# The last expert pair's scatter in front of the overflow test, one signal for each bank, and earlier reads of the overflow count

## The edit

TensorE runs `last_scatter` in front of the read of the count and the overflow blocks instead of behind them, and signals after each of the four banks, not after each half of the tokens; VectorE's statistics wait for each bank. VectorE and ScalarE read the count before they start on pair 15; their tests stay where they were. Inside an overflow block VectorE gets one more wait.

```diff
 def scatter(b):
-                        take(e, ("acc", q, n), bank=2 * q + n, by=(s_fin, q + 1))
+                        take(e, ("acc", q, n), bank=2 * q + n, by=(s_fin, 2 * q + n + 1))
 def last_scatter(b):
     for q in range(2):
         for n in range(2):
             ...
                     ins = e.matmul(ps[2 * q + n][:, :], ...)
-                ins.then_inc(s_fin)
+                    ins.then_inc(s_fin)
 # TensorE
         for p in range(NE // 2):
             pair(p, Eb[p % 2], p + 1 < NE // 2)
             ledger(p)
+        e.wait_ge(*emptied(("sgt", NE // 2 - 1)))
+        last_scatter(NE // 2 - 1)
         e.wait_ge(s_ovi, 2)
         n_ov = e.value_load(ovi[0:1, 16:17], min_val=0, max_val=NOV)
         with ExitStack() as more:
             ...
-        e.wait_ge(*emptied(("sgt", NE // 2 - 1)))
-        last_scatter(NE // 2 - 1)
 # VectorE; ScalarE has the same move of the read, in front of sigmoid(b, 0)
         for b in range(NE // 2):
+            if b == NE // 2 - 1:
+                e.wait_ge(s_ovi, 2)
+                n_ov = e.value_load(ovi[0:1, 16:17], min_val=0, max_val=NOV)
             gates(b)
             ...
-        e.wait_ge(s_ovi, 2)
-        n_ov = e.value_load(ovi[0:1, 16:17], min_val=0, max_val=NOV)
 # VectorE, in an overflow block
                 expert_out(b)
+                e.wait_ge(s_scat, b)
 # VectorE, layer norm
         for n in range(2):
-            e.wait_ge(s_fin, n + 1)
             for i in range(2):
+                e.wait_ge(s_fin, 2 * n + i + 1)
                 at = tail(e.bn_stats(bst[n][:, i, :], accs[n][i][:, :]))
```

## The program it belongs to

```python
def moe_ffn(y, router_w, router_b, w_gate, b_gate, w_up, b_up, w_down, b_down):
    logits = (yf @ router_w + router_b).astype(jnp.float32)
    top_val, top_idx = lax.top_k(logits, TOP_K)
    gates = jax.nn.softmax(top_val, axis=-1)
    ...
    def expert_block(args):
        xb, e = args
        gt = jnp.minimum(xb @ w_gate[e] + b_gate[e], SWIGLU_LIMIT)
        up = jnp.clip(xb @ w_up[e] + b_up[e], -SWIGLU_LIMIT, SWIGLU_LIMIT)
        hdn = gt * jax.nn.sigmoid(SWIGLU_ALPHA * gt) * (up + 1.0)
        return hdn @ w_down[e] + b_down[e]
    ...
    contrib = ys[dest] * gates.reshape(-1)[order][:, None]
    return jax.ops.segment_sum(contrib, tok, num_segments=n_tok)

# second_block, its last two lines
    ffn = moe_ffn(x, ...)
    x = layer_norm(DEEPNORM_ALPHA * x + ffn, ln2_g, ln2_b)
```

## Baseline

| | |
|---|---|
| Time, median of 3 runs | 2199.19 us (2197.61 to 2202.82) |
| Profiled execution | 2198.84 us, span 2197.2 us |
| Mean granted clock of TensorE | 0.984 |
| TensorE matmul busy | 2080.6 us, 95% of the span |
| VectorE, ScalarE busy | 845.2 us (38%), 585.0 us (27%) |
| Share of the 16 DMA engines by the weights' queue | 68.0% |
| Memory traffic over the span | 269 GB/s |

### One profiled run, no edit

How to read it: one execution, slowest core, us unless ns; L and a number is a source line. 1 busy time by engine, 2 the same in 40 slices (tenths; PEclk the granted TensorE clock), 3 DMA queues, 4 the chain that set the end, 5 groups by cost and what they waited for, 6 DMA issues and landing times.

```text
span 2197.2 us, 27385 instructions
## 1 busy us (share of the span) xinstructions
PE 2080.6 (95%) x11614; PEld 1389.7 (63%) x11614; DVE 845.2 (38%) x1566; ACT 585.0 (27%) x1002; POOL 71.5 (3%) x119
## 2 busy tenths in 40 slices
PE   7999999999999899999998999999999989999997
PEld 5787887878777479999888833433434333434332
DVE  4355533453583767745465521211111111111012
ACT  4223322342332656534365210000000000000001
POOL 0000000000000320000040000000000000000000
PEclk9999999999999999999999999999999999999998
DMA  9543433422421664545524899999999999999996
GB/s 368 200 152 115 153 115 128 155 79 100 171 77 56 222 219 154 180 159 184 191 97 186 325 370 403 428 428 428 427 428 427 428 428 427 427 427 428 427 409 268
DMA packets 164819, 592.88 MB, mean 270 GB/s; under 512 B 9138, under 2 KB 83890, under 8 KB 139348
## 3 DMA queue, kind: packets, MB, share of 16 engines
q1 hardware_dynamic: 163028, 589.68, 68.0%
q10 hardware_dynamic: 1664, 1.39, 0.2%
HBM read 590.00 MB, written 1.05 MB: 269 GB/s over the span
## 4 chain that ended last, share of the span: by engine, by line
PE 78%; DMA 14%; DVE 3%; ACT 2%; issue 2%; SPq 1%; ACTq 0%; DVEq 0%
PE ps L1007 23%; PE ps L290 14%; PE ps L292 14%; PE ps L291 14%; DMA ring<-in_w_up_dram 10%; DMA ring<-in_ada_w_dram 3%; PE ps L956 3%; PE ps L975 2%; PE ps L436 2%; DVE wr L1141 2%; ACT big L2126 1%; PE ps L1032 1%; PE ps L655 1%; PE ps L444 0%; SPq L2268 0%
## 5 line engine op out<-in xcount | busy, mean ns | idle before, releaser
L1007 PE MATMUL ps<-ring,big 128*64 128x512 f32 x3008 | 684.9, 607 | 56.2 <-DMA ring<-in_w_up_dram 35.6
L1007 PEld LDWEIGHTS ps<-ring,big 128*64 128x64 f32 x3008 | 245.2, 140 | 465.7 <-issue 456.8
L290 PE MATMUL ps<-h_hi,wr 128*128 128x512 f32 (+1 forms) x960 | 337.1, 351 | 2.3 <-DVE big L1378 1.1
L1141 DVE TENSOR_TENSOR wr<-ring,wr 128x1024 fp32r<-128x1024 f32 (+1 forms) x248 | 286.5, 1211 | 134.6 <-ACT wr L1826 134.5
L291 PE MATMUL ps<-h_lo,wr 128*128 128x512 f32 (+1 forms) x960 | 330.4, 344 | 0.0
L292 PE MATMUL ps<-h_hi,wr 128*128 128x512 f32 (+1 forms) x960 | 330.2, 344 | 0.0
L1826 ACT CAST wr<-ring 128x1024 fp32r<-128x1024 f32 (+1 forms) x248 | 239.3, 1032 | 115.9 <-PE ps L292 93.3
L290 PEld LDWEIGHTS ps<-h_hi,wr 128*128 128x128 f32 x960 | 182.5, 190 | 37.1 <-issue 10.4
L291 PEld LDWEIGHTS ps<-h_lo,wr 128*128 128x128 f32 x960 | 182.6, 190 | 22.0 <-issue 1.4
L292 PEld LDWEIGHTS ps<-h_hi,wr 128*128 128x128 f32 x960 | 182.4, 190 | 21.6
L2126 ACT ACTIVATE big<-ps,s 128x128 f32<-128x128 f32 x64 | 24.0, 456 | 357.7 <-PE ps L956 357.7
(11 more groups left out here) (343 smaller groups left out, 2620.8 us busy)
## 6 DMA issues: line engine op xcount, KB each, us to landing
ring<-in_w_gate_dram SPq DMA_DIRECT2D x62, 2048.0 KB, 22.1
ring<-in_w_up_dram SPq DMA_DIRECT2D x59, 2048.0 KB, 18.3
ring<-in_w_down_dram SPq DMA_DIRECT2D x57, 2048.0 KB, 22.0
ring<-in_ada_w_dram SPq DMA_DIRECT2D x24, 2048.0 KB, 11.4
ring<-in_ffn_w_up_dram SPq DMA_DIRECT2D x44, 1024.0 KB, 7.6
ring<-in_ffn_w_down_dram SPq DMA_DIRECT2D x16, 1408.0 KB, 6.2
ring<-in_w_in_dram SPq DMA_DIRECT2D x9, 2048.0 KB, 7.9
ring<-in_odd_w_qkv_dram SPq DMA_DIRECT2D x6, 2048.0 KB, 7.8
```

What stands on the lines that cost most here:

```text
L290: e.matmul(o, l[0], r[0], start=first, stop=False)
L1007: ins = e.matmul(pts[hf][HALF[z], :], lhs[:, k, HALF[z]], wt, start=k == 0, stop=False, skip_group_check=True)
L1141: e.tensor_tensor(wr[:, x], ring[:, x], h.bitcast(F32), SUB).then_inc(s_wlo, 1)
```

## On the chip

Run time stayed within half a per cent, down by 0.14%.

The changed kernel takes 2197.03 us (median of 20 runs, 2193.46 to 2201.54) against 2199.61 us before (20 runs, 2197.59 to 2202.82). The ratio is 0.9986, 95% interval 0.9980 to 0.9992: 3.1 us less, between 1.8 and 4.4 us.

The account below looks back on a forecast made before the run. TensorE was taken to set the end behind the last expert matmul, with the finish then hanging on VectorE. Normalization 4.9 us earlier, with nothing changed behind it, gave 2199.19 - 4.9 = 2194.3 us, range 2192.4 to 2196.8.

Parts of the forecast that it names:

- The gap goes: TensorE, behind the last expert matmul: 2.52 us of issue disappear with the scatter in front of the test.
- The first statistics start 1.1 us behind the last expert matmul: VectorE: statistics of the first bank at about 2180.0 us, the last expert matmul ending at 2178.89 us.
- the jump: VectorE behind its copy: if its jump takes 2.52 us, statistics start at 2181.3 and the gain is 3.8 us.
- The scatter gets shorter by 1.8 us: TensorE's last scatter: about 3.5 us instead of 5.38 without the gap, ending near 2182.4 instead of 2186.79.
- The early reads cost nothing: VectorE and ScalarE, before the last pair: their reads of the count fall into long idle times, at no cost.
- The separate signals let the statistics run earlier: VectorE, during the scatter: statistics run bank by bank, the aggregate at 2181.6, ScalarE's normalization at 2183.0, 4.9 us earlier.

## Looking back

### Why the prediction was right in direction and in its main step, and too large in size

The main cause of the measured 3.1 us (1.8 to 4.4) is that the last scatter of TensorE no longer waits for TensorE's read of the overflow count and its jump over the unused blocks. The wait that stuck out took 2.52 us in the profiled execution before and 0.02 us after. With this move alone the kernel took 0.9982 of the time before (0.9972 to 0.9992), and its tail, from the end of the last expert matmul to the end of the span, was 14.73 us instead of 18.31; the whole change has 13.99 us. With the signals and the early reads but without the move the ratio was 0.9994 (0.9985 to 1.0003).

The forecast was 4.9 us less, 2194.3 us with a range up to 2196.8. The median of the 20 runs, 2197.03, is 0.2 us above that range; taken from the 2199.19 us on which the forecast stood, the ratio gives 2196.1 us, inside it. It was given 0.6 to be faster by over 0.2%; it came out at 0.14%. Step by step:

- **The gap goes.** Forecast 2.52 us, measured 2.50. Right, but not all of it is the read: in the trace before the read lay under the last matmuls (it started 2.12 us ahead of their end), and what stuck out was the rest of a jump of 3.6 us.
- **The first statistics start 1.1 us behind the last expert matmul.** Measured 2.23 us. This is the step of the sum that missed: VectorE's jump over the unused blocks stood in it at nothing. The forecast had named the jump as a risk and priced it at 1.1 us; it was real. Without VectorE's test and overflow blocks the statistics start at 1.15 us and the tail is 13.25 us, 5.06 shorter than before, close to the 4.9 of the sum; with them it is 13.99 us, 4.32 shorter. So the jump took back 0.74 us, less than priced, because the second bank is ready by then and its statistics follow without a wait. With the read of the count put back in front of the jump the statistics start at 3.00 us and the tail is 14.76 us.
- **The scatter gets shorter by 1.8 us, from 5.38 to about 3.5, because the gap no longer brings a low clock.** The changed kernel's scatter takes 3.67 us at a granted clock of 1.00, so the trace fits. But the forecast took the 5.38 us of one execution for all. Of four traces with the gap in front of the scatter, two show it at a granted clock of 0.68 and 5.38 us long, two at 1.00 and 3.67 to 3.69 us, with gaps even longer (2.74 and 2.81 us against 2.52 and 2.23). TensorE's clock is at one of two levels, 1.2 or 2.4 GHz, and in the first two it was at the lower one for a part of the scatter. The gap alone therefore doesn't decide it, and the 1.7 us are saved only where they are lost.

That leaves the 1.2 us between the 4.32 us of the two tails and the 3.1 us of the times. Two accounts fit, and the runs don't separate them:

- The kernel before loses the clock only in some executions. Against a tail of 16.82 us, with the gap and at full clock, the change brings 2.83 us; against 18.31 us, 4.32 us; the measured 3.1 us lie between. But the two traces at full clock are of kernels with early reads, and both traces of the kernel before show the loss.
- The kernel before always loses it, and the kernels with early reads take some 1 to 1.7 us more ahead of the tail. The times lean this way. With the scatter moved and VectorE and ScalarE reading the count behind the last pair, as before, the kernels gained about what their tails did (4.0 us against 3.58 with a signal for each half of the tokens, 3.1 against 3.52 with one for each bank), while the three timed kernels with early reads gained less than theirs: 3.1 against 4.32 us with the whole change, 1.3 against 2.27 with the signals and early reads but without the move, and -0.2 against 1.49 with the early reads alone. Each of these differences is inside the interval of its time.

The other two steps:

- **The early reads cost nothing.** Alone they gave a ratio of 1.0001 (0.9991 to 1.0010). They take about 0.75 us off the tail of the changed kernel (14.76 and 14.79 us without them, 13.99 with), as they let VectorE jump earlier, which wasn't in the sum. The times don't show this gain: the ratio is 0.9986 with the early reads and 0.9986 (0.9977 to 0.9995) without.
- **The separate signals let the statistics run earlier.** With the reads of the count behind the last pair they brought nothing: the tail is 14.73 us with two signals, one for each half of the tokens, and 14.76 and 14.79 us with four, one for each bank, since VectorE arrives last anyway. Without the move, where VectorE is early, they took the tail from 16.82 to 16.04 us. What they bring in the full change, with early reads, wasn't tried alone.

The two profiled executions before and after had spans of 2197.2 and 2197.4 us, and this was not the change giving its gain back: the second was 4.5 us behind at the end of its last expert matmul, 3.6 us of it from a stretch at 780 to 850 us where the granted clock was 0.95 instead of 1.00. One point stays open. The four traces of kernels with early reads all ended the last expert matmul later (2181.85 to 2186.18 us) than the five of kernels that read the count behind the last pair (2178.54 to 2179.41 us). Sorted like this by chance alone would be rare (1 of 126 ways to draw four out of nine). In the changed kernel's trace most of that is there by 850 us, long before the reads run, so running the reads isn't its cause, and the time of the kernel with the early reads alone doesn't show it; but its interval leaves room for up to 2.2 us, and a cost of the program that holds the reads, for a reason that no run here shows, isn't excluded.

### What to carry to other kernels

Work that is ready should stand in front of a run-time test: the test costs its engine microseconds even where nothing is to be done (2.5 us of TensorE's time here), and once the slowest engine is freed, the next one's jump comes into view (VectorE's, 0.74 us of the end). Reading the value early, in idle time, took 0.75 us off the tail here, but no gain in the time was shown for it; so time it before keeping it. Before a clock loss from one trace enters a sum, look at further executions of the same kernel: if the loss comes only in some, it counts only in part.

### What the runs showed of the hardware

A jump over unused code cost microseconds here. From VectorE's branch to its first statistics it took about 3.0 us in the changed kernel and 2.9 us in the same kernel with the read of the count put back behind the last pair, where neither TensorE nor data were missing for the last microsecond; ScalarE, with far shorter blocks, issued its table load 0.5 to 0.6 us behind its branch (the length of the skipped code was not varied by itself); of TensorE's read and jump 2.23 to 2.81 us stuck out behind the last matmul, and its branch records are 3.4 to 3.9 us long. Both traces have a fetch of instructions 1.0 us behind VectorE's branch, 0.3 to 0.5 us long, and the first statistics come 1.5 us behind its end; in the kernel without VectorE's jump this fetch is missing. That the fetch causes the delay is read from this order in time and wasn't tested by itself.

The Trainium skill, "Runtime: NRT & Kernel Launch", section "Instruction fetch mechanics", says that a taken branch to a target outside the fetched pages forces a DMA fetch of the target page before execution goes on. The traces agree: the fetch is there, and the stall it goes with is 2.9 to 3.0 us on VectorE.

The profile puts VectorE's idle time in front of the first statistics down to TensorE's scatter (2.36 us) although VectorE's own jump ended it. The releaser in a row is inferred; the kernel without the jump, whose statistics start 1.1 us earlier, is what showed it.
